# All four output copies on ScalarE, and sixteen conditionals side by side, in a one-core decoder layer with a mixture of experts

## The chip, the cores and the metric

The kernel runs on one core of a Trainium2 chip. The metric is the time of one execution on the device in microseconds. Before the change the median of three executions is 1791.59 us (1791.45 to 1797.37).

## The reference

One decoder layer for 256 prompt tokens and 8 sample tokens (264 rows of 2048 fp32 values): an input projection, retention heads and sparse attention heads, an output projection, a layer norm, a mixture of experts (32 experts, two for each token), a second layer norm. The change touches the mixture of experts, which in the reference is:

```python
gate = p_grp * p_top / p_top.sum(-1, keepdims=True)
eid = (grp[:, None] * EXPERTS_PER_GROUP + i_top).reshape(-1)
...
def expert_block(args):
    xb, e = args
    hb = jax.nn.silu(xb @ w_gate[e]) * (xb @ w_up[e])
    return hb @ w_down[e]
...
y = yb.reshape(-1, d)[dest] * gate.reshape(-1)[order][:, None].astype(xt.dtype)
return jnp.zeros_like(xt).at[tok].add(y).reshape(shp)
```

`w_gate` and `w_up` are 2048x512 for each expert, `w_down` is 512x2048, all fp32: 12 MB of weights for each expert.

## The kernel before

Three phases follow each other: `phase_f` (projections, prompt mixer), `phase_s` (sample mixer) and `phase_m` (output projection, layer norm, router, experts, last layer norm). Each is written engine by engine; what an engine does stands in a fixed order, and semaphores join the engines.

In `phase_m` the experts' work is cut into blocks of BS = 32 token slots. NB = 34 blocks are static: one for each expert, and a second one for each of the two fullest experts (N_WIDE = 2), so experts 2 and 3 in order have two blocks each. SyncE streams the weights through a ring of 17 slots of 1 MB, 12 slots for each expert, in the order in which the router listed the experts; a slot is filled again once TensorE has counted up `used`.

For a block b TensorE gathers the 32 token rows with one-hot matmuls (`gather`, L1854), turns them (`turn`, L1861), computes gate and up (`hidden`, L1880), turns the hidden values (L1890) and multiplies by `w_down` (`down`, L1902) into bank 4 of PSUM, four strips of 32 partitions x 512 columns. ScalarE copies strips 0 and 1 to the tile `ye` and counts `d_ye` (L1478); VectorE copies strips 2 and 3 and counts `d_yv` (L1684). `down` of the next block, and every matmul that reads `ye`, waits for both. Four blocks fill `ye`; then `combine` scatters them back to the tokens (L1911) and VectorE adds the sums (L1692).

An expert with more slots in use than its static blocks hold gets overflow blocks. There can be up to NOVER = 16; how many there are is only known on the chip. After the static blocks each of SyncE, ScalarE, VectorE and TensorE loads that number into a register (`extra`, L1387) and runs `over(0)`: one conditional, whose body is the work of overflow block 0 and, inside it, the conditional of block 1, and so on 16 deep. When the number is 0, one branch passes all 16 bodies. The profiled execution has no overflow block: each line of the static blocks has exactly the count of 34 blocks.

Behind the conditionals TensorE combines the last two blocks (L1911, 12 calls), VectorE adds them (L1772) and computes the last layer norm, and ScalarE writes the output.

Of the kernel before, what the change touches and what calls it, by code (L numbers as in the profile page):

```python
# [38 lines left out]
CHUNK = 512  # L39
# [6 lines left out]
BS = 32  # L46
NOVER = 2 * T // BS
N_FIRST, N_WIDE = 2, 2
NB = NE + N_WIDE
N_GROUP = -(-NB // 4)  # L50
# [1238 lines left out]
def phase_m(nc, a, o, m, sem):  # L1289


    arena, ps, xt = m.arena, m.ps, m.xt
# [38 lines left out]
    ye = big(D)  # L1331
# [4 lines left out]

    names = (
        "c_in c_x0 c_x1 c_x2 c_x3 c_gbt c_gb c_bcol c_gw c_cols c_diag c_spread c_hp c_tr c_rows_in c_lt c_lt_in c_mv c_std c_h c_lg c_gx c_sub c_exp c_e c_cum c_order c_idx "
        "used d_sel d_gath d_xg d_xt d_xm d_xs d_gu d_sil d_hb d_ht d_hs d_dn d_ye d_yv d_turn d_turned d_comb d_add d_ln d_ln_free o_code o_eq f_ln f_comb f_add f_mv f_std f_o f_st ")
    S = {n: sem(n) for n in names.split()}  # L1340
    full = m.full
    fills = [0] * NSLOT
# [26 lines left out]
    n_units = 12  # L1369
# [6 lines left out]
    def down_done(b):  # L1376
        if b in held:
            return S["d_dn"], held.index(b) + 1
        return S["used"], n_wo + 12 * (position[b] if b < NB else NE + b - NB) + 12
# [3 lines left out]
    with nc.Block() as block:  # L1383
# [5 lines left out]
        @block.sync  # L1389
        def _(sp):  # L1390
            def weights(s, eid, j):
                if j < 8:
                    src = (wg, wu)[j % 2][eid, :, 4 * (j // 2):4 * (j // 2) + 4, :]
                    sp.dma_start(ring[:, s].rearrange("p (k f) -> p k f", k=4), src).then_inc(full[s], 16)  # L1394
                else:
                    sp.dma_start(ring[:, s], wd[eid, :, j - 8, :]).then_inc(full[s], 16)  # L1396

            for c in range(N_EARLY, n_wo):
                project_in(sp, a, m, c)
            for e in range(NE):  # L1400
                eid = e
                if e == N_FIRST:
                    sp.wait_ge(S["c_order"], 1)
                if e >= N_FIRST:
                    eid = sp.value_load(m.order[0:1, e - N_FIRST:e - N_FIRST + 1], min_val=0, max_val=NE - 1)
                for j in range(12):
                    c = n_wo + 12 * e + j
                    if c >= NSLOT:
                        sp.wait_ge(S["used"], c - NSLOT + 1)
                    weights(chunk_slot(e, j)[0], eid, j)  # L1410
            for k, name in enumerate(("ln2_g", "ln2_b")):
                sp.wait_ge(S["used"], n_wo + 12 * NE + k - NSLOT + 1)
                sp.dma_start(ln2[k], a[name].broadcast_to([P, D])).then_inc(S["f_ln"], 16)
            n_over = extra(sp)

            def over(i):
                with sp.If(n_over > i):
                    eid = sp.value_load(m.over[0:1, i:i + 1], min_val=0, max_val=NE - 1)
                    for j in range(12):
                        s, _, free = over_slot(12 * i + j)  # L1420
                        sp.wait_ge(S["used"], free)
                        weights(s, eid, j)
                    if i + 1 < NOVER:
                        over(i + 1)

            over(0)
            sp.wait_ge(S["f_st"], 48)

        @block.scalar
        def _(act):  # L1430
# [43 lines left out]

            def outputs(b, first):
                act.wait_ge(*down_done(b))
                for n in (0, 1):
                    last = A.copy(ye[first:first + BS, n * CHUNK:(n + 1) * CHUNK], ps[BS * n:BS * n + BS, 4, :])  # L1478
                last.then_inc(S["d_ye"], 1)

# [13 lines left out]
                    act.wait_ge(S["c_idx"], 1)  # L1494
                outputs(b, BS * (b % 4))
            n_over = extra(act)

            def over(i):
                with act.If(n_over > i):
                    gathered(NB + i)  # L1500
                    gates_turned(N_GROUP + i, 64, BS)
                    hidden(NB + i)
                    hidden_turned(NB + i)
                    act.wait_ge(S["d_comb"], n_units * (N_GROUP - 1 + i))
                    outputs(NB + i, 64)
                    if i + 1 < NOVER:
                        over(i + 1)

            over(0)
            for t, (_, n) in enumerate(TOK):  # L1510
                act.wait_ge(S["f_mv"], t + 1)
                _, R = acc[t]
# [7 lines left out]
        def _(v):  # L1520
# [10 lines left out]
            for j in (0, 1):  # L1531
                last = v.tensor_scalar(diag[0:n_lg, j], ident[0:n_lg, 0:n_lg], cols[0:n_lg, j:j + 1], None, ALU.mult)
# [20 lines left out]
            for t, (_, n) in enumerate(TOK):  # L1553
                last = v.bn_aggr(agg[0:n, t, :], stats[0:n, t].rearrange("p a b -> p (a b)"))
# [123 lines left out]
                v.wait_ge(S["d_sil"], b + 1)  # L1678
                v.tensor_tensor(hb[64:P, :], hb[64:P, :], ps[64:P, 0, 0:2 * P], ALU.mult).then_inc(S["d_hb"], 1)  # L1679

            def outputs(b, first):
                v.wait_ge(*down_done(b))
                for n in (2, 3):
                    last = v.tensor_copy(ye[first:first + BS, n * CHUNK:(n + 1) * CHUNK], ps[BS * n:BS * n + BS, 4, :])  # L1684
                last.then_inc(S["d_yv"], 1)

            def add_outputs(n):
                for u in range(n_units):
                    out, R = acc[u // 4]
# [48 lines left out]
            for b in range(NB):  # L1738
                if b in (2, 4):
                    residual(b // 2 - 1)  # L1740
                hidden(b)
                if b + 1 < NB:
                    turned(b + 1)
                if b % 4 == 2 and b // 4 + 1 < N_GROUP:
                    v.wait_ge(S["d_turn"], b // 4 + 1)
                    select(code, P * (b // 4 + 1), 0, P)
                if b % 4 == 0 and b:
                    add_outputs(b // 4 - 1)
                outputs(b, BS * (b % 4))
            n_over = extra(v)  # L1750

            def over(i):
                with v.If(n_over > i):
                    v.wait_ge(S["d_turn"], N_GROUP + i)
                    v.wait_ge(S["d_gath"], NB + i)
                    select(ov_code, BS * i, 64, BS, i)
                    turned(NB + i)
                    hidden(NB + i)
                    v.wait_ge(S["d_comb"], n_units * (N_GROUP - 1 + i))
                    outputs(NB + i, 64)  # L1760
                    add_outputs(N_GROUP - 1 + i)
                    if i + 1 < NOVER:
                        over(i + 1)

            over(0)

            v.wait_ge(S["f_ln"], 32)
            for t, (out, R) in enumerate(acc):
# [17 lines left out]
        def _(pe):  # L1786
# [106 lines left out]
            def down(b, slots, release):  # L1893
                pe.wait_ge(S["d_hs"], b + 1)
                if b:
                    pe.wait_ge(S["d_ye"], b)
                    pe.wait_ge(S["d_yv"], b)
                for f in range(4):
                    s, filled = slots[f]
                    pe.wait_ge(full[s], filled)  # L1900
                    for n in range(4):
                        last = pe.matmul(ps[BS * n:BS * n + BS, 4, :], hs[:, f % 2, f // 2, :], ring[:, s, n * CHUNK:(n + 1) * CHUNK],  # L1902
                                         start=(f == 0), stop=(f == 3))
                    if release:
                        last.then_inc(S["used"], 1)
                if not release:
                    last.then_inc(S["d_dn"], 1)
# [5 lines left out]

            def combine(n, n_ye, n_turned, rows):
                pe.wait_ge(S["d_ye"], n_ye)
                pe.wait_ge(S["d_yv"], n_ye)
                pe.wait_ge(S["d_turned"], n_turned)
                for u in range(n_units):
                    if n_units * n + u >= 3:
                        pe.wait_ge(S["d_add"], n_units * n + u - 2)  # L1920
                    unit(u, rows, 5 + u % 3).then_inc(S["d_comb"], 1)
# [20 lines left out]
                    combine(b // 4 - 1, b, b // 4, slice(0, P))  # L1942
                down(b, slots[8:12], ends_position[b])
            n_over = extra(pe)

            def over(i):
                with pe.If(n_over > i):
                    slots = [over_slot(12 * i + j)[0:2] for j in range(12)]
                    pe.wait_ge(S["d_sel"], N_GROUP + i + 1)
                    gather(NB + i, 64)  # L1950
                    pe.wait_ge(S["d_add"], n_units * (N_GROUP - 1 + i))
                    pe.wait_ge(S["d_turned"], N_GROUP + i)
                    turn_gates(64, BS)
                    turn(NB + i)
                    hidden(NB + i, slots[0:8], True)
                    turn_hidden(NB + i)
                    down(NB + i, slots[8:12], True)
                    combine(N_GROUP - 1 + i, NB + i + 1, N_GROUP + i + 1, slice(64, 96))
                    pe.wait_ge(S["d_add"], n_units * (N_GROUP + i))
                    if i + 1 < NOVER:  # L1960
                        over(i + 1)

            over(0)
            pe.wait_ge(S["d_ye"], NB)
            pe.wait_ge(S["d_yv"], NB)
            pe.wait_ge(S["d_turned"], N_GROUP)
            pe.wait_ge(S["d_add"], n_units * (N_GROUP - 1))
            for u in range(n_units):
# [99 lines left out]
```

## Time and profile before

| | |
|---|---|
| median of three executions | 1791.59 us |
| profiled execution | 1791.59 us |
| its span, first to last instruction | 1789.8 us |
| static blocks, from the first gather to the last down matmul | 791.75 to 1744.1 us |
| last combine, layer norm and output | 1747.6 to 1789.8 us |
| TensorE busy | 1493.3 us (83%) |
| VectorE busy | 625.1 us (35%) |
| ScalarE busy | 230.4 us (13%) |
| mean rate of all DMA | 334 GB/s |

Times in a row are counted from the first instruction of the span. A busy time in a row is what the engine spent in the group of instructions, the time behind the bar is how long it stood idle just before them, with what ended the idle time. "PEld" is TensorE's weight load, "PEq", "PEldq", "ACTq", "DVEq" and "SPq" are the instruction queues of the engines, in which branches, waits and DMA issues are recorded that don't count as busy.

### The profile page before, as it was taken

Reading aid. Unit: us, or ns where it says so; the run is one execution under the profiler, and the core shown is the slowest. Engines: PE = TensorE matmul, PEld = TensorE weight load, DVE = VectorE, ACT = ScalarE, POOL = GpSimd, SP = SyncE. Lnnn points to the kernel's source line nnn. Section 1 sums busy time; section 2 is a strip of 40 time slices with the busy share of each in tenths; the row PEclk is TensorE's granted clock in tenths of the full one; section 3 lists DMA queues with packets and bytes.
Section 4 is the critical chain, followed back from the end, with each engine's and each line's share of the span. In section 5 each row is a group of like instructions: output and inputs, shape, how many; then the busy total and the mean of one; then the engine's idle time right before and its main releaser. Section 6 shows DMA issues by size and latency. Waiting matters only on the chain.

```text
span 1789.8 us, 25216 instructions
## 1 busy us (share of the span) xinstructions
PE 1493.3 (83%) x10680; PEld 864.5 (48%) x10680; DVE 625.1 (35%) x1278; ACT 230.4 (13%) x550; POOL 70.3 (4%) x88
## 2 busy tenths in 40 slices
PE   3999999999797999949997867778769677787684
PEld 2787788888675577723332322323223223232231
DVE  0654476687554111164531312122203121122026
ACT  0012311201263100021110100000101000001000
POOL 2110000110110000000000000000000000000000
PEclk9999999999899899968998988989879788888895
DMA  9996377896799899409989999999999999999991
GB/s 280 303 301 194 105 260 245 265 296 210 293 366 391 306 281 323 141 29 419 419 361 419 420 419 420 418 420 419 419 419 419 419 419 420 418 420 418 420 386 53
DMA packets 236255, 597.41 MB, mean 334 GB/s; under 512 B 13984, under 2 KB 173280, under 8 KB 179808
## 3 DMA queue, kind: packets, MB, share of 16 engines
q1 hardware_dynamic: 216320, 499.22, 73.8%
q0 software_dynamic: 9792, 75.57, 10.8%
q10 hardware_dynamic: 10024, 20.94, 3.2%
q8 instruction: 87, 1.43, 0.3%
q14 instruction: 32, 0.26, 0.0%
HBM read 586.63 MB, written 17.48 MB: 338 GB/s over the span
## 4 chain that ended last, share of the span: by engine, by line
DMA 34%; PE 26%; DVE 2%; SPq 2%; issue 1%; ACT 0%; ACTq 0%; DVEq 0%
DMA arena<-in_w_up 32%; PE ps L1880 6%; PE ps L1825 6%; PE ps L1911 5%; PE ps L1854 4%; PE ps L1902 3%; DMA arena<-in_w_down 2%; SPq L1394 1%; PE ps L1816 0%; PE ps L1861 0%; ACT arena L1461 0%; DVE arena L1782 0%; DVE arena L1783 0%; DMA arena<-in_b_r 0%; SPq L1396 0%
## 5 line engine op out<-in xcount | busy, mean ns | idle before, releaser
L1880 PE MATMUL ps<-arena 128*32 128x256 f32 x4352 | 320.6, 442 | 172.7 <-DMA arena<-in_w_up 171.2
L638 PE MATMUL ps<-arena 128*128 128x264 f32 x1664 | 383.9, 389 | 29.1 <-DMA arena<-in_w_in 29.1
L638 PEld LDWEIGHTS ps<-arena 128*128 128x128 f32 x1664 | 313.7, 191 | 83.1 <-issue 27.3
L1880 PEld LDWEIGHTS ps<-arena 128*32 128x32 f32 x4352 | 169.3, 123 | 325.7 <-issue 271.6
L1854 PE MATMUL ps<-arena 128*32 128x512 f32 (+1 forms) x816 | 187.4, 1029 | 10.7 <-DVE arena L1664 10.7
L1679 DVE TENSOR_TENSOR arena<-arena,ps 64x256 f32<-64x256 f32 x34 | 14.4, 424 | 422.9 <-ACT arena L1465 422.8
L1902 PE MATMUL ps<-arena 128*32 128x512 f32 x1088 | 158.7, 689 | 3.0 <-DMA arena<-in_w_down 3.0
L1825 PE MATMUL ps<-arena 128*128 128x264 f32 x512 | 120.9, 394 | 1.4 <-PEq L2019 1.4
L1911 PE MATMUL ps<-arena,keep 128*128 128x512 f32 (+3 forms) x216 | 113.9, 687 | 3.6 <-issue 3.6
L1825 PEld LDWEIGHTS ps<-arena 128*128 128x128 f32 x512 | 96.8, 192 | 23.8 <-issue 7.8
L1673 DVE TENSOR_TENSOR arena<-ps,arena 128x512 f32<-128x512 f32 x34 | 23.5, 692 | 193.9 <-PE ps L1861 193.9
L1854 PEld LDWEIGHTS ps<-arena 128*32 128x32 f32 (+1 forms) x816 | 29.8, 120 | 120.6 <-issue 106.5
L1902 PEld LDWEIGHTS ps<-arena 128*32 128x32 f32 x1088 | 41.5, 124 | 88.1 <-issue 82.2
L1684 DVE COPY arena<-ps 32x512 f32<-32x512 f32 x68 | 47.0, 691 | 85.4 <-PE ps L1902 84.5
L555 DVE TENSOR_TENSOR arena<-arena 128x2048 f32<-128x2048 f32 x32 | 73.4, 2293 | 9.6 <-DMA arena<-in_cmp_k,arena 5.8
L557 DVE TENSOR_TENSOR arena<-arena 128x1024 f32<-128x1024 f32 (+2 forms) x96 | 75.0, 781 | 3.3
L1692 DVE TENSOR_TENSOR arena<-arena,ps 128x512 f32<-128x512 f32 (+1 forms) x96 | 65.5, 686 | 20.6 <-PE ps L1911 20.5
L1911 PEld LDWEIGHTS ps<-arena,keep 128*128 128x128 f32 (+3 forms) x216 | 37.7, 181 | 70.4 <-issue 62.2
L1478 ACT COPY arena<-ps 32x512 f32<-32x512 f32 x68 | 39.1, 575 | 252.5 <-PE ps L1902 252.1
L1465 ACT ACTIVATE arena<-ps 64x256 f32<-64x256 f32 x34 | 12.8, 376 | 442.3 <-PE ps L1880 442.3
L1142 PE MATMUL ps<-arena 128*128 128x128 f32 x320 | 44.1, 293 | 2.5 <-ACT arena L978 2.5
L978 ACT COPY arena<-ps 128x512 f32<-128x512 f32 x80 | 41.0, 601 | 27.2 <-PE ps L1142 27.1
(405 smaller groups left out, 1026.1 us busy)
## 6 DMA issues: line engine op xcount, KB each, us to landing
arena<-in_w_gate SPq DMA_DIRECT2D x128, 1024.0 KB, 26.7
arena<-in_w_up SPq DMA_DIRECT2D x128, 1024.0 KB, 27.0
arena<-in_w_down SPq DMA_DIRECT2D x128, 1024.0 KB, 27.0
arena<-in_w_in SPq DMA_DIRECT2D x52, 1024.0 KB, 6.9
arena<-in_w_o SPq DMA_DIRECT2D x16, 1024.0 KB, 11.6
arena<-in_w_cmp_k POOLq DMA_DIRECT2D x8, 512.0 KB, 8.1
arena<-in_w_cmp_v POOLq DMA_DIRECT2D x8, 512.0 KB, 6.8
arena<-in_win_k SPq DMA_DIRECT2D x8, 512.0 KB, 6.6
```

The lines of the kernel that those rows point to most:

```text
L555: done.link(v.tensor_tensor(x4, x4, wsl[:, u // 2 % 2].unsqueeze(2).broadcast_to([P, 8, KV, DH]), ALU.mult))
L557: done.link(v.tensor_tensor(rows[:, 0:w], rows[:, 0:w], rows[:, w:2 * w], ALU.add))
L638: last = pe.matmul(ps[:, n % 2, 0:T], ring[:, n % FRONT_SLOTS, k, :], x[:, k, :], start=(k == 0), stop=(k == KT - 1))
L978: A.copy(keys_t[:, i % 2, c], ps[:, 5 + n % 3, :]).then_inc(S["s_keys"], 1)
L1142: last = pe.transpose(ps[:, 5 + n % 3, j * P:(j + 1) * P], rows[:, kv * DH:(kv + 1) * DH], ident)
L1684: last = v.tensor_copy(ye[first:first + BS, n * CHUNK:(n + 1) * CHUNK], ps[BS * n:BS * n + BS, 4, :])
L1692: v.tensor_tensor(out[:, cols], out[:, cols], ps[R, 5 + u % 3, :], ALU.add).then_inc(S["d_add"], 1)
L1825: last = pe.matmul(ps[:, n % 2, 0:T], ring[:, PLACE[n], k * P:(k + 1) * P], xt[:, k, :], start=(k == 0), stop=(k == KT - 1))
L1854: last = pe.matmul(ps[BS * q:BS * q + BS, 2, :].rearrange("p (a c) -> p a c", a=4), pick[0:n, t, at:at + BS], h_by_k[t][:, 4 * q:4 * q + 4 ...
L1880: last = pe.matmul(ps[BS * q:BS * q + BS, 0, 0:CHUNK // 2], xs[:, kk * 4 + i, :], ring[:, s, at:at + CHUNK // 2], start=(k == 0), stop=(k ...
L1902: last = pe.matmul(ps[BS * n:BS * n + BS, 4, :], hs[:, f % 2, f // 2, :], ring[:, s, n * CHUNK:(n + 1) * CHUNK], start=(f == 0), stop=(f = ...
L1911: return pe.matmul(ps[acc[u // 4][1], bank, :], sel_t[rows, t0:t0 + n], ye[rows, u % 4 * CHUNK:(u % 4 + 1) * CHUNK], start=True, stop=True)
```

## The change

It does two things. `outputs` of VectorE goes, with the semaphore `d_yv` and all waits for it, and ScalarE copies all four strips. And the recursion `over(0)` becomes a plain loop: 16 conditionals that stand one behind the other, each with the body of one overflow block, on all four engines.

```diff
@@ scalar
             def outputs(b, first):
                 act.wait_ge(*down_done(b))
-                for n in (0, 1):
+                for n in range(4):
                     last = A.copy(ye[first:first + BS, n * CHUNK:(n + 1) * CHUNK], ps[BS * n:BS * n + BS, 4, :])
                 last.then_inc(S["d_ye"], 1)
@@ vector
-            def outputs(b, first):
-                v.wait_ge(*down_done(b))
-                for n in (2, 3):
-                    last = v.tensor_copy(ye[first:first + BS, n * CHUNK:(n + 1) * CHUNK], ps[BS * n:BS * n + BS, 4, :])
-                last.then_inc(S["d_yv"], 1)
...
-                outputs(b, BS * (b % 4))
@@ tensor, in down(b); the same in combine and before the last combine
                 if b:
                     pe.wait_ge(S["d_ye"], b)
-                    pe.wait_ge(S["d_yv"], b)
@@ tensor; sync, scalar and vector alike
-            def over(i):
+            for i in range(NOVER):
                 with pe.If(n_over > i):
                     slots = [over_slot(12 * i + j)[0:2] for j in range(12)]
...
                     pe.wait_ge(S["d_add"], n_units * (N_GROUP + i))
-                    if i + 1 < NOVER:
-                        over(i + 1)
-
-            over(0)
             pe.wait_ge(S["d_ye"], NB)
-            pe.wait_ge(S["d_yv"], NB)
```

On TensorE, behind the last static block (its `down` is the row with x16), before the change: the branch L1947 stands at the head of each body, and the bodies follow each other with nothing between them.

```order
L1902 MATMUL ps<-arena 32x512 x16
L1387 TENSOR_LOAD keep
L1387 ISA x2
L1947 COMPARE_AND_BRANCH
L1854 MATMUL ps<-arena 32x512 x12
L1866 MATMUL ps<-keep,arena 32x128 x2
L1866 MATMUL ps<-keep,arena 32x8
L1861 MATMUL ps<-keep,arena 128x128 x4
L1880 MATMUL ps<-arena 32x256 x64
L1890 MATMUL ps<-keep,arena 128x64 x2
```

After the change, the end of the first body and the head of the second at the same place (the lines have other numbers: L1920 is the conditional, L1886 the combine).

```order
L1877 MATMUL ps<-arena 32x512 x16
L1886 MATMUL ps<-arena,keep 128x512 x8
L1886 MATMUL ps<-arena,keep 8x512 x4
L1920 UNCONDITIONAL_BRANCH
L1920 COMPARE_AND_BRANCH
L1830 MATMUL ps<-arena 32x512 x12
```

A body is 113 matmul calls in both. The target of a compare-and-branch was the end of all 16 bodies; now it is the next compare-and-branch, behind one body, so 16 of them are executed one after the other where there was one.

On ScalarE, the last static block before the change:

```order
L1465 ACTIVATE arena<-ps 64x256
L1469 COPY arena<-ps 128x128
L1473 COPY keep<-ps 64x264
L1478 COPY arena<-ps 32x512 x2
L1387 TENSOR_LOAD keep
```

and after it:

```order
L1460 ACTIVATE arena<-ps 64x256
L1464 COPY arena<-ps 128x128
L1468 COPY keep<-ps 64x264
L1473 COPY arena<-ps 32x512 x4
L1387 TENSOR_LOAD keep
```

Two more copies stand at the end of each block; nothing else of ScalarE's order moves. VectorE's two copies at that place are gone, so behind its product L1679 of the last block it comes to its conditionals at once.

## Rows read from the trace of the kernel before

**Rows 1.** The page: span, TensorE's share, and 40 slices of the span.
```profile
span 1789.8 us, 25216 instructions
PEclk9999999999899899968998988989879788888895
GB/s 280 303 301 194 105 260 245 265 296 210 293 366 391 306 281 323 141 29 419 419 361 419 420 419 420 418 420 419 419 419 419 419 419 420 418 420 418 420 386 53
```
**Rows 2.** The page's costliest groups: TensorE's and the two output copies.
```profile
L1880 PE MATMUL ps<-arena 128*32 128x256 f32 x4352 | 320.6, 442 | 172.7 <-DMA arena<-in_w_up 171.2
L1902 PE MATMUL ps<-arena 128*32 128x512 f32 x1088 | 158.7, 689 | 3.0 <-DMA arena<-in_w_down 3.0
L1684 DVE COPY arena<-ps 32x512 f32<-32x512 f32 x68 | 47.0, 691 | 85.4 <-PE ps L1902 84.5
L1478 ACT COPY arena<-ps 32x512 f32<-32x512 f32 x68 | 39.1, 575 | 252.5 <-PE ps L1902 252.1
```
**Rows 3.** The chain that ended last: start us, us, what.
```profile
1715.22 26.93 DMA arena<-in_w_down
...
1742.19 1.98 PE ps L1902 x8
...
1745.01 0.59 DVE arena L1684
1745.60 2.08 issue
1747.68 20.92 PE ps L1911 x24
```
**Rows 4.** Timeline of TensorE, ScalarE, VectorE, 921 to 935 us: start, us, what, idle before.
```profile
921.29 1.16 ACT L1478 COPY arena<-ps 32x512 f32<-32x512 f32 x2 [3.22 <-PE ps L1902]
928.23 0.38 ACT L1465 ACTIVATE arena<-ps 64x256 f32<-64x256 f32 x1 [5.77 <-PE ps L1880]
934.67 3.64 PE L1902 MATMUL ps<-arena 128*32 128x512 f32 x32
```
**Rows 5.** Timeline of the end.
```profile
1734.75 0.42 DVE L1679 TENSOR_TENSOR arena<-arena,ps 64x256 f32<-64x256 f32 x1 [6.90 <-ACT arena L1465]
1744.20 1.16 ACT L1478 COPY arena<-ps 32x512 f32<-32x512 f32 x2 [7.76 <-PE ps L1902]
1745.49 1.28 ACT L1513 ACT_TABLE_LOAD   x1
1747.65 0.50 PEld L1911 LDWEIGHTS ps<-arena,keep 64*128 64x128 f32 x2 [5.26 <-issue]
1749.83 0.69 DVE L1772 TENSOR_TENSOR arena<-arena,ps 128x512 f32<-128x512 f32 x1 [4.24 <-PE ps L1911]
1758.52 0.29 ACT L1513 ACTIVATE arena<-arena,keep 128x1 f32<-128x1 f32 x1 [11.74 <-DVE arena L1778]
```
**Rows 6.** The branches, one line each: duration ns min/median/max, first and last start.
```profile
L1947 PEldq COMPARE_BRANCH  x1: 4337/4337/4337, 1743.1 to 1743.1; - x1
L1499 ACTq COMPARE_BRANCH  x1: 50/50/50, 1745.0 to 1745.0; - x1
L1753 DVEq COMPARE_BRANCH  x1: 76/76/76, 1745.1 to 1745.1; - x1
```
**Rows 7.** DMA of 1743 to 1746, 1744.7 to 1744.9, 1747.5 to 1748.0, 1748 to 1748.1 us.
```profile
q8 instruction: 1, 0.02, 2.1%
...
q8 instruction: 1, 0.02, 32.0%
...
DMA packets 0, 0.00 MB, mean 0 GB/s; under 512 B 0, under 2 KB 0, under 8 KB 0
...
q8 instruction: 1, 0.02, 65.4%
```
**Rows 8.** DMA queues of the whole span: packets, MB, share of 16 engines.
```profile
q8 instruction: 87, 1.43, 0.3%
q14 instruction: 32, 0.26, 0.0%
```
**Rows 9.** Groups of TensorE's instructions in the 34 static blocks.
```profile
L1854 PE MATMUL ps<-arena 128*32 128x512 f32 (+1 forms) x816 | 187.4, 1029 | 10.7 <-DVE arena L1664 10.7
L1911 PE MATMUL ps<-arena,keep 128*128 128x512 f32 (+3 forms) x216 | 113.9, 687 | 3.6 <-issue 3.6
L1861 PE MATMUL ps<-keep,arena 128*128 128x128 f32 x136 | 24.5, 307 | 15.1 <-ACT arena L1461 15.1
```
**Rows 10.** Windows: us, busy us (instructions) by engine, clock, DMA share, GB/s.
```profile
1747.60:1769.00 21.40, 20.91 (x24) 6.03 (x24) 13.07 (x22) 0.59 (x2) 0.00 (x0) 0.50 0.01 2
```

More of the change, by code:

```diff
@@ L1338, in phase_m @@
         "c_in c_x0 c_x1 c_x2 c_x3 c_gbt c_gb c_bcol c_gw c_cols c_diag c_spread c_hp c_tr c_rows_in c_lt c_lt_in c_mv c_std c_h c_lg c_gx c_sub c_exp c_e c_cum c_order c_idx "
-        "used d_sel d_gath d_xg d_xt d_xm d_xs d_gu d_sil d_hb d_ht d_hs d_dn d_ye d_yv d_turn d_turned d_comb d_add d_ln d_ln_free o_code o_eq f_ln f_comb f_add f_mv f_std f_o f_st ")
+        "used d_sel d_gath d_xg d_xt d_xm d_xs d_gu d_sil d_hb d_ht d_hs d_dn d_ye d_turn d_turned d_comb d_add d_ln d_ln_free o_code o_eq f_ln f_comb f_add f_mv f_std f_o f_st ")
     S = {n: sem(n) for n in names.split()}
@@ L1496, in _ @@
             n_over = extra(act)
-            def over(i):
+            for i in range(NOVER):
                 with act.If(n_over > i):
@@ L1505, in over @@
                     outputs(NB + i, 64)
-                    if i + 1 < NOVER:
-                        over(i + 1)
-            over(0)
             for t, (_, n) in enumerate(TOK):
@@ L1748, in _ @@
                     add_outputs(b // 4 - 1)
-                outputs(b, BS * (b % 4))
             n_over = extra(v)
-            def over(i):
+            for i in range(NOVER):
                 with v.If(n_over > i):
@@ L1758, in over @@
                     hidden(NB + i)
-                    v.wait_ge(S["d_comb"], n_units * (N_GROUP - 1 + i))
-                    outputs(NB + i, 64)
                     add_outputs(N_GROUP - 1 + i)
-                    if i + 1 < NOVER:
-                        over(i + 1)
-            over(0)
             v.wait_ge(S["f_ln"], 32)
@@ L1915, in combine @@
                 pe.wait_ge(S["d_ye"], n_ye)
-                pe.wait_ge(S["d_yv"], n_ye)
                 pe.wait_ge(S["d_turned"], n_turned)
@@ L1944, in _ @@
             n_over = extra(pe)
-            def over(i):
+            for i in range(NOVER):
                 with pe.If(n_over > i):
@@ L1959, in over @@
                     pe.wait_ge(S["d_add"], n_units * (N_GROUP + i))
-                    if i + 1 < NOVER:
-                        over(i + 1)
-            over(0)
             pe.wait_ge(S["d_ye"], NB)
-            pe.wait_ge(S["d_yv"], NB)
             pe.wait_ge(S["d_turned"], N_GROUP)
```

## The prediction

> **What bounds the kernel now.** I read the slices first: from about 800 us to the end of the experts the DMA moves 418 to 420 GB/s in nearly every slice, and only the last slices fall [rows 1]. The groups say the same: TensorE's gate and up matmuls stood idle for 172.7 us, 171.2 of them for weights [rows 2]. So the expert phase goes at the rate at which weights arrive, and work on ScalarE or VectorE inside it is free as long as it ends before TensorE needs it. Then I read the chain of waits at its end: last weights, last down matmuls (until 1744.2), two VectorE copies (until 1745.60), then 2.08 us called "issue", in which TensorE waited for no engine or transfer, then its last combine at 1747.68 [rows 3]. From there to the end nothing overlaps with weights any more: each us by which that combine starts later is a us of the kernel.
>
> What TensorE did in those 2.08 us stands in its queue: the branch that passes the 16 overflow bodies starts at 1743.1 and takes 4.337 us, to 1747.42 [rows 6]; the first weight load of the combine follows at 1747.65 [rows 5]. So that branch, not the copies, already ends the wait today. What it waited for is instruction code: queue q8 brings one packet between 1744.7 and 1744.9, the only one from 1743 to 1746 [rows 7]. Its share there, 2.1% of 16 engines over 3 us, is 1.01 us of transfer. q8 brought 87 packets with 1.43 MB, q14 32 with 0.26 MB [rows 8]; together 1.69 MB for 25216 instructions [rows 1], 67 B each, and 85% of it is q8, as TensorE has 85% of the instructions. So q8 is TensorE's code, in pages of 16.4 KB, some 250 instructions. No packet starts between 1747.5 and 1748.0, the next does in 1748.0 to 1748.1 and lasts 65.4% of 16 times 0.1 us, 1.05 us [rows 7]: once TensorE has landed, the page behind the landing page is fetched.
>
> **The copies.** ScalarE gets 68 more copies of 0.575 us (39 us), VectorE loses 68 of 0.691 us (47 us) [rows 2]. In a block the copies now take 4 x 0.575 = 2.3 us instead of 1.4. A usual block: copies from 921.29, ScalarE's next instruction at 928.23, the next down matmul, which waits for them, at 934.67 [rows 4]. The extra 1.15 us fit into 5.8 us of ScalarE's idle time and 12 us before TensorE asks. Cost 0; if that cover were gone it would be 0.9 us for each block, 31 us in all, but the bank and ScalarE are free here. VectorE's saved time is worth nothing either, since it waits for others. In the last block the copies end at 1744.20 + 2.3 = 1746.5 instead of 1745.60. Alone that is still hidden behind the branch that ends at 1747.42. Cost 0.
>
> **The conditionals.** SyncE's have nothing behind them but the final wait. ScalarE's body is 8 instructions before, 10 after; VectorE's 36 before, 34 after. ScalarE's single branch took 0.05 us, and its next instruction followed at 1745.49 [rows 5, 6]. Both engines now execute 16 branches, but ScalarE is not wanted before 1758.52 and VectorE, which comes to them at about 1735.2 behind L1679, not before 1749.83 [rows 5]. If each of VectorE's 34 x 16 = 544 instructions' pages cost it a fetch as dear as TensorE's, that is about three pages, 13 us: hidden. Cost 0.
>
> TensorE's are the change. How far is a jump? The static blocks show it by 34: L1880 128 matmuls, L1902 32 [rows 2], L1854 24, L1861 4, and L1911 216 / 9 combines = 24 [rows 9], with 5 of L1866 and L1890: 217 matmuls, as many weight loads, 8 waits and 2 branches, 444 instructions or 1.8 pages. Sixteen bodies are 28 pages. The one old branch fetched its target and cost 4.34 us. Each of 16 new ones goes 1.8 pages on: about 12 land two pages on, about 4 on the next page.
> - 12 jumps two pages on. The page behind the last landing page is the only one under way, and not the one wanted; I take the 4.34 us of the row for each: 52.1 us.
> - 4 jumps onto the next page. The first finds it there, since TensorE was running towards it: 0.1 us. For the others it is just being fetched: 0.65 us from landing to the packet (1747.42 to 1748.07), 1.05 us of transfer, and 1.6 us from the packet's end to execution (1744.8 + 1.0 to 1747.42), 3.3 us each, 9.9 us.
>
> Together 62.1 us from 1743.1, so TensorE leaves them at 1805.2 and the combine starts at 1805.4 instead of 1747.65: 57.8 us later. Behind it nothing changes: the granted clock is already 0.50 there (the 1.2 GHz level) [rows 10], so the longer idle time can't slow the combine further, and its 21 us and the 21 us behind it stay. The profiled execution took 1791.59 us, span 1789.8, which is the median too: 1791.6 + 57.8 = 1849.4 us.
>
> Bounds of this case: below, 3.3 us for each of the 12 (1.1 us of the row's 4.34 lie before the running matmuls ended at 1744.2, and may be a wait for them) and nothing for the next page: 39.6 us, +35. Above, 16 jumps at 4.34 + 1.05 us, each behind the transfer of the page it doesn't want: 86 us, +82. I take the row's own 4.34.
>
> The Trainium skill ("Runtime: NRT & Kernel Launch", Instruction fetch mechanics) says that a taken branch whose target lies outside the two pages at hand makes the engine wait for a fetch. The packet at 1744.8 within the branch agrees [rows 6, 7]. By that rule most of the new jumps miss.
>
> **Rivals.**
> 1. More code is held than two pages. If eight pages are, every jump lands on held code, and only the streaming of 28 pages is left: 21 packets back to back at 1.03 us are 21.6 us, plus 3.3 us for the last; the combine starts at about 1768, +20 us, 1812 (with nothing held at the start +28). For it: the row shows one jump over 28 pages, so it can't tell two pages from eight. Against it: after landing one packet came, not several [rows 7]. The same section of the Trainium skill gives TensorE 128 KiB of instruction memory, eight such pages; no row here shows its depth.
> 2. Jump and prefetch don't overlap: each of the 12 first waits out the 3.3 us of the unwanted page, 7.6 us each, 91.7 + 9.9 = 102 us, +97, 1889. Nothing speaks for it but that one queue carries both.
> 3. The other side, not slower: a short jump is as cheap as ScalarE's, 0.05 us [rows 6], because the code is held or streamed far enough. Sixteen of them end by 1744.2. Then the copies decide: they end at 1746.5, and with the 0.23 us between branch and weight load the combine starts at 1746.7, 0.9 us earlier: 1790.7 us. It decides as long as the 16 jumps take under 3.4 us, 0.21 us each. ScalarE's jump went over 16 x 8 = 128 instructions, half a page of TensorE's. Against it: TensorE's goes 1.8 pages. The Trainium skill ("Advanced Engine Details and Errata", Control Flow Timing) gives about 108 ns for a compare-and-branch, which would make 1.7 us of 16.
>
> **How the numbers follow.** Main case, a fetch for nearly every jump: 0.58, own range 1827 to 1873, predicted 1849. Rival 1: 0.17. Rival 2: 0.10. Rival 3: 0.12. The rest, 0.03, is a gain from somewhere that I don't see. The range goes from 1810, to hold rival 1, to 1880, past the main case: that leaves rivals 2 and 3 out, about 2 in 10. This kernel's measurements can tell 0.5% (9 us) from no change; rival 3 is "same", rival 1 and above "slower": faster 0.02, same 0.12, slower 0.86.
>
> **What would show it.** Right: 16 branch records on TensorE between 1743 and about 1805 us, most of 4 to 5 us, with some 25 q8 packets there; the combine's 24 matmuls still 20.9 us long and the expert phase unchanged at 420 GB/s; four copies on ScalarE ending near 1746.5 with nobody waiting. Rival 1 shows as branches of about 1 us and packets back to back, rival 3 as branches under 0.2 us and the copies L1473 as what the combine waits for. The forecast is wrong if the expert phase itself gets longer, or if VectorE or ScalarE come late out of their own conditionals.

## The result

The changed kernel takes 1861.21 us (median of four executions, 1859.26 to 1865.76), the kernel before in the same session 1794.48 us (1791.45 to 1798.53). The ratio is 1.0375, with a 95% interval of 1.0341 to 1.0407: 66.7 us slower. The forecast was 1849.4 us, +57.8, with a range of 1810 to 1880.

The profiled execution of the changed kernel took 1857.28 us. From its page: the span, TensorE's clock and the DMA rate in 40 slices, the code queues, and three groups (columns as in [rows 1, 2, 8, 9]).

```profile
span 1855.5 us, 25235 instructions
...
PEclk9999999999888899799998889888898898878755
...
GB/s 280 304 280 200 120 287 236 246 270 240 328 385 347 317 332 183 68 294 418 336 419 419 420 418 420 418 419 420 418 419 419 419 419 419 419 419 419 241 6 48
...
q8 instruction: 112, 1.84, 0.5%
q14 instruction: 36, 0.29, 0.0%
...
L1856 PE MATMUL ps<-arena 128*32 128x256 f32 x4352 | 318.7, 439 | 176.9 <-DMA arena<-in_w_up 175.3
...
L1886 PE MATMUL ps<-arena,keep 128*128 128x512 f32 (+3 forms) x216 | 111.6, 676 | 68.6 <-issue 68.6
...
L1473 ACT COPY arena<-ps 32x512 f32<-32x512 f32 x136 | 78.3, 576 | 254.6 <-PE ps L1877 253.3
```

Beside [rows 1, 2] the expert phase is as before: 418 to 420 GB/s, and the same wait for weights, 175.3 us instead of 171.2. What is new are a slice of 241 GB/s and one of 6 behind it, the 68.6 us of "issue" ahead of the combine L1886 (3.6 us in [rows 9]), and 25 more packets of TensorE's code, 1.84 MB instead of the 1.43 of [rows 8]. ScalarE has its 136 copies, 78.3 us, and stands idle ahead of them as long as before, 254.6 us.

The chain that ended last, from the last weights on, answers [rows 3]:

```profile
1715.87 26.91 DMA arena<-in_w_down
...
1742.82 1.98 PE ps L1877 x8
...
1746.58 0.59 ACT arena L1473
1747.17 66.21 issue
1813.38 20.92 PE ps L1886 x24
```

The last copies end at 1747.17, and nothing that the profile shows as work releases the combine: it starts at 1813.38, where it was 1747.68. That is 65.70 us later, and the span is 65.7 us longer. The last down matmuls themselves start 0.63 us later than in [rows 3] (1742.82 instead of 1742.19); the other 65.1 us lie between them and the last combine. TensorE's queue shows what fills it (one row for the line, then single ones of its 16 records in the order of time; ns min/median/max, start us):

```profile
L1920 PEldq COMPARE_BRANCH  x16: 384/4724/5712, 1743.8 to 1809.7; - x16
...
L1920 PEldq COMPARE_BRANCH  x1: 384/384/384, 1743.8 to 1743.8; - x1
...
L1920 PEldq COMPARE_BRANCH  x1: 5712/5712/5712, 1744.2 to 1744.2; - x1
...
L1920 PEldq COMPARE_BRANCH  x1: 4743/4743/4743, 1754.8 to 1754.8; - x1
...
L1920 PEldq COMPARE_BRANCH  x1: 3567/3567/3567, 1759.6 to 1759.6; - x1
```

Sixteen branches where [rows 6] has one, back to back from 1743.8 to 1813.2. Read one by one: one of 0.38 us, four of 3.04 to 3.57 (mean 3.40) and eleven of 4.64 to 5.71 (mean 4.96), together 68.5 us. The stretches of the changed kernel (us, busy us and instructions of PE, PEld, DVE, ACT, POOL, clock, DMA share, GB/s) show that TensorE and VectorE do nothing else meanwhile and ScalarE only its copies, and that the combine goes at the same clock of 0.50 as in [rows 10], in the same 20.91 us:

```profile
1744.80:1813.30 68.50, 0.00 (x0) 0.00 (x0) 0.00 (x0) 3.59 (x5) 0.00 (x0) 0.50 0.05 12
1813.30:1834.30 21.00, 20.91 (x24) 6.06 (x24) 12.71 (x21) 0.59 (x2) 0.00 (x0) 0.50 0.00 1
```

### The profile page after: what moved, and what is told of

Read it like the earlier page. It is cut to its first block, busy times and chain, and to the rows that moved or that the text cites. A ratio compares the mean times of both kernels' runs of the same rounds, so it can differ in the third digit from the quotient of the medians.

```text
span 1855.5 us, 25235 instructions
## 1 busy us (share of the span) xinstructions
PE 1498.6 (81%) x10680; PEld 874.5 (47%) x10680; DVE 577.6 (31%) x1210; ACT 270.3 (15%) x618; POOL 69.9 (4%) x88
## 3 DMA queue, kind: packets, MB, share of 16 engines
q8 instruction: 112, 1.84, 0.5%
## 4 chain that ended last, share of the span: by engine, by line
DMA 30%; PE 25%; issue 4%; SPq 4%; DVE 2%; ACT 1%; ACTq 0%; DVEq 0%
DMA arena<-in_w_up 28%; PE ps L1856 7%; PE ps L1801 6%; PE ps L1886 5%; PE ps L1830 4%; SPq L1394 3%; PE ps L1877 3%; DMA arena<-in_w_down 1%; SPq L1396 1%; PE ps L1837 1%; PE ps L1792 0%; ACT arena L1456 0%; DVE arena L1758 0%; DVE arena L1759 0%; DMA arena<-in_b_r 0%
## 5 line engine op out<-in xcount | busy, mean ns | idle before, releaser
L1856 PE MATMUL ps<-arena 128*32 128x256 f32 x4352 | 318.7, 439 | 176.9 <-DMA arena<-in_w_up 175.3
L1886 PE MATMUL ps<-arena,keep 128*128 128x512 f32 (+3 forms) x216 | 111.6, 676 | 68.6 <-issue 68.6
L1877 PE MATMUL ps<-arena 128*32 128x512 f32 x1088 | 162.6, 701 | 3.0 <-DMA arena<-in_w_down 3.0
L1473 ACT COPY arena<-ps 32x512 f32<-32x512 f32 x136 | 78.3, 576 | 254.6 <-PE ps L1877 253.3
L1886 PEld LDWEIGHTS ps<-arena,keep 128*128 128x128 f32 (+3 forms) x216 | 37.2, 179 | 134.6 <-issue 124.9
L1142 PE MATMUL ps<-arena 128*128 128x128 f32 x320 | 48.5, 315 | 2.2 <-ACT arena L978 2.2
L978 ACT COPY arena<-ps 128x512 f32<-128x512 f32 x80 | 41.9, 604 | 29.8 <-PE ps L1142 29.7
L1456 ACT COPY arena<-ps 128x512 f32<-128x512 f32 x34 | 19.9, 585 | 178.4 <-PE ps L1830 178.4
```

What stands on the lines that cost most here:

```text
L1142: last = pe.transpose(ps[:, 5 + n % 3, j * P:(j + 1) * P], rows[:, kv * DH:(kv + 1) * DH], ident)
L1856: last = pe.matmul(ps[BS * q:BS * q + BS, 0, 0:CHUNK // 2], xs[:, kk * 4 + i, :], ring[:, s, at:at + CHUNK // 2], start=(k == 0), stop=(k ...
L1886: return pe.matmul(ps[acc[u // 4][1], bank, :], sel_t[rows, t0:t0 + n], ye[rows, u % 4 * CHUNK:(u % 4 + 1) * CHUNK], start=True, stop=True)
```

## The experiments

The theory was the forecast's: TensorE's 16 taken branches each wait for a page of code. The rivals were the copies, another engine's conditionals, the amount of code passed, and a price for every branch whatever its length. No execution of any of these kernels had an overflow block.

**The copies alone.** Four copies on ScalarE, conditionals nested as before.

```diff
-                for n in (0, 1):
+                for n in range(4):
                     last = A.copy(ye[first:first + BS, n * CHUNK:(n + 1) * CHUNK], ps[BS * n:BS * n + BS, 4, :])
...
```

VectorE's `outputs` and `d_yv` go as in the change itself.

> Only the copies change: ScalarE copies all four strips, the conditionals stay nested. Theory (TensorE's branches cost the time): no difference that can be measured, within 0.3% of before; the last copies end about 0.9 us later, still behind the one branch of 4.3 us, and the combine starts at most 0.1 us later behind the last down matmul. Rival (the copies hold TensorE up in every block): up to 34 x 0.9 = 31 us slower, or the whole 66 us.

Measured: 1793.76 us beside 1793.97 us, ratio 0.9997 (0.9978 to 1.0016). The timeline of its end (start, us, what, idle before):

```profile
1747.21 1.94 PE L1892 MATMUL ps<-arena 128*32 128x512 f32 x8 [1.44 <-DMA arena<-in_w_down]
1749.22 2.35 ACT L1478 COPY arena<-ps 32x512 f32<-32x512 f32 x4 [7.76 <-PE ps L1892]
...
1752.44 2.04 PE L1901 MATMUL ps<-arena,keep 64*128 64x512 f32 x2 [3.29 <-ACT arena L1478]
```

The four copies take 2.35 us and end at 1751.57; the combine starts 0.87 us behind them, when its one branch (4.17 us) is over, and 3.29 us behind the down matmuls, no later than the 3.56 us of before. By the times the copies cost nothing that an interval of -4 to +3 us can show, and by the chain they hold up nothing.

**The conditionals alone.** All four engines side by side, copies two and two.

```diff
-            def over(i):
+            for i in range(NOVER):
                 with pe.If(n_over > i):
...
-                    if i + 1 < NOVER:
-                        over(i + 1)
-
-            over(0)
```

> Only the conditionals change: 16 side by side on all four engines, output copies two and two as before. Theory: the whole loss, 62 to 70 us over before (3.5 to 3.9%), with 16 branch records on TensorE that sum to 68 us. Rival (copies): 35 us or less.

Measured: 1859.95 us, ratio 1.0369 (1.0345 to 1.0392), +66.0 us: the whole loss. Its chain has "1745.76 70.28 issue" between the last VectorE copy and the combine. Its branches sum to 71.6 us, 68 expected; here even the first one missed its page (4.16 us).

**Only TensorE's side by side, and only the others'.** The same edit on one engine, or on the three others.

> Only TensorE's conditionals stand side by side; SyncE, ScalarE and VectorE keep theirs nested. Theory: the whole loss, 62 to 70 us, branches sum to 66 to 70 us. Rival (another engine comes late out of its own conditionals, or the engines' code fetches hinder each other): clearly less than 60 us.

> The reverse: SyncE, ScalarE and VectorE side by side, TensorE nested. Theory: no loss, within 8 us of before; VectorE and ScalarE leave their conditionals by about 1749 us of the span, before TensorE's first sums come. Rival: several us to tens of us slower.

Measured: 1861.92 us for TensorE alone, +68 us, branches 72.1 us in sum, a little over the 66 to 70 expected. With the others side by side and TensorE nested 1795.09 us, +1.1 us, one branch record of 4.41 us. Each is a single execution, and those of the kernel before lie between 1792.53 and 1801.94 us: that can't tell 1 us from none, but it can tell 68. One expectation missed in the second run: VectorE was to be out of its conditionals by 1749 us. Its branches, its first sums behind them, and TensorE's combine:

```profile
L1742 DVEq COMPARE_BRANCH  x16: 56/56/76, 1748.6 to 1757.3; - x16
...
1757.57 2.48 DVE L1757 TENSOR_TENSOR arena<-arena,ps 128x512 f32<-128x512 f32 x4 [8.53 <-PE ps L1896]
...
1751.20 20.92 PE ps L1896 x24
```

With two copies still on VectorE it comes to its conditionals only behind them, and its first sum starts 6.4 us behind the combine, where it was 2.2 us [rows 3, 5]. It makes that up with four sums in a row; the combine takes its 20.92 us all the same. In the changed kernel VectorE's 16 branches start between 1736.3 and 1747.3 us and ScalarE's between 1745.6 and 1748.2, so both are out over 65 us before they are wanted. The loss is TensorE's alone.

**The distance of a jump: pairs.** Eight conditionals side by side on TensorE, a second one nested in each.

```diff
-                    if i + 1 < NOVER:
+                    if (i + 1) % 2:
                         over(i + 1)
 
-            over(0)
+            for i in range(0, NOVER, 2):
+                over(i)
```

> TensorE has 8 conditionals side by side, each with a second one nested in it: 8 jumps of 3.5 pages instead of 16 of 1.8, the same 28 pages passed in all. Theory (price by the jump): 8 branch records of 4.3 to 5.7 us, about 39 us in all, 33 to 38 us over before. Rival (price by the code passed, as if it were streamed): the same 68 us as with 16, 60 us or more over before, 8 records of 8 to 9 us.

Measured, in one execution: 1825.67 us beside 1792.66, +33.0 us. The branch line of this kernel:

```profile
L1947 PEldq COMPARE_BRANCH  x8: 3947/4848/5018, 1743.3 to 1776.6; - x8
```

Eight records, 37.8 us in sum. The same 28 pages are passed, at half the price: the cost goes with the jumps, not with the code between them.

**Short bodies.** TensorE's 16 conditionals side by side, as when they alone were; their bodies leave out the gate and up matmuls of an overflow block (which isn't executed, but would be wrong without them).

```diff
                     turn(NB + i)
-                    hidden(NB + i, slots[0:8], True)
                     turn_hidden(NB + i)
```

> TensorE has 16 conditionals side by side whose bodies leave out the gate and up matmuls of the overflow blocks (no overflow block is executed in these runs, so only the length of a jump changes): 188 instructions or 0.74 page instead of 1.8. Theory (price by the page that isn't there yet): about 4 branches stay in their page and take 0.1 to 0.4 us, about 12 land on the next page and take 3.0 to 3.6 us each, one of them less since its page is there; 33 to 40 us in all, about 32 us over before. Rival (price by the branch, whatever its length): 16 of 4.3 to 5 us, 66 us over before.

Measured, in one execution: 1823.84 us, +31.2 us. The line, and three of its records that follow each other:

```profile
L1946 PEldq COMPARE_BRANCH  x16: 217/2974/3648, 1746.0 to 1779.4; - x16
...
L1946 PEldq COMPARE_BRANCH  x3: 219/3017/3077, 1750.5 to 1753.9; - x3
```

Six records of 0.22 to 0.49 us and ten of 2.7 to 3.6 us, 32.7 us in sum. I had expected four and twelve. The median of all 16 is 2.97 us where it was 4.72, and the cheapest 0.22: there is no fixed price of a branch; within a page it is short, onto the next page, right behind a landing, 3.1 us.

**Time between the jumps.** The full bodies again, TensorE's alone side by side, and four register loads ahead of each conditional but the first.

```diff
             for i in range(NOVER):
+                for _ in range(4 if i else 0):
+                    pe.value_load(m.over[0:1, NOVER:NOVER + 1], min_val=0, max_val=NOVER)
                 with pe.If(n_over > i):
```

> TensorE's 16 conditionals side by side with full bodies; ahead of each but the first stand four register loads, about 0.87 us each, 3.5 us, 52 us in all. Theory (a jump right behind a landing collides with the fetch of the page behind it, and pays the wait for it): by then that page is there, so jumps to the next page fall from 3.4 us to under 0.5 us and those two pages on from 4.96 us to the single branch's 4.3 us; branch records sum to 45 to 51 us instead of 68.5, total about 97 us over before. Rival (a jump costs what it costs, whatever is under way): the records keep 68 us, total about 117 us over before.

Measured, in one execution: 1876.28 us, +83.6 us; the loads took 2.6 us for each conditional, not 3.5, so the total is lower than the 97 us expected. The branch records are what was asked:

```profile
L1948 PEldq COMPARE_BRANCH  x16: 439/3465/4272, 1746.4 to 1831.4; - x16
...
L1948 PEldq COMPARE_BRANCH  x2: 439/2032/3624, 1781.6 to 1784.6; - x2
```

Their sum fell from 72.1 us (the same layout without loads, the run with only TensorE's side by side) to 45.8. Four jumps onto the next page take 0.44 to 0.86 us instead of a mean of 3.33, and eleven two pages on take 3.33 to 3.85, mean 3.55, instead of 4.95; I had expected 4.3 for these. So the 4.95 us of a jump right behind a landing are put together from two things: a miss costs 3.55 us on its own, and 1.4 us more are paid because the page behind the landing page is fetched at the same time. The forecast's 4.34 us was neither of the two. The packets show it. Of the changed kernel, 1749.97 to 1754.83 us, the length of one jump:

```profile
q8 instruction: 2, 0.03, 4.5%
```

and of the kernel with the loads, 1757 to 1763 us:

```profile
q8 instruction: 2, 0.03, 2.2%
```

4.5% of 16 engines over 4.86 us are 3.5 us for two packets, 1.75 each; 2.2% over 6 us are 2.1 us, 1.06 each, as the single one of [rows 7]. The wanted page doesn't wait for the other one, its transfer takes longer. Its packet alone, in the changed kernel from 1755.8 to 1756 (branch at 1754.85) and with the loads from 1763.7 to 1763.9 (branch at 1762.82):

```profile
q8 instruction: 1, 0.02, 72.5%
...
q8 instruction: 1, 0.02, 36.6%
```

These are 2.32 and 1.17 us for the same 16 KB. Over the eleven jumps of each run the wanted packet starts 1.13 and 1.01 us behind its branch and lasts 2.21 and 1.12 us.

**An outer conditional.** The changed kernel, with all 16 inside one more.

```diff
+            with pe.If(n_over > 0):
-            for i in range(NOVER):
+                for i in range(NOVER):
-                with pe.If(n_over > i):
+                    with pe.If(n_over > i):
...
```

> The changed kernel with all four copies on ScalarE and the 16 conditionals side by side, but on each engine inside one outer conditional (any overflow block at all). Theory: the loss is gone, within 0.3% of before, TensorE has one branch record of about 4.3 us. Rival (the layout of the code, not the branches executed, costs the time): it stays at 60 us or more.

Measured: 1794.35 us beside 1792.66, ratio 1.0005 (0.9991 to 1.0018). One branch record of 4.06 us. Code of nearly the same layout, one jump: the loss is gone. What costs the time is the branches executed, not where the code lies.

**The single branch, later.** The kernel before with four register loads ahead of TensorE's one branch.

> The kernel before with four register loads on TensorE ahead of its one branch, so that the branch starts about 2.6 us later, when the last down matmuls have ended. It asks why the single branch took 4.34 us and the spaced ones of two pages only 3.55 us. Theory a (the branch's record holds a wait for the matmuls still running): it falls to 3.4 to 3.7 us. Theory b (the length of the jump, 28 pages instead of 1.8, or the other traffic): it stays at 4.1 to 4.4 us. Total 1 to 3 us over before in both.

Measured, in one execution: 3.75 us instead of 4.34, just over the edge of theory a's 3.4 to 3.7. The total is 1799.5 us beside 1795.05, 4.5 us more where 1 to 3 were expected; from the last landing of weights to the combine it is 7.6 us (1747.95 to 1755.51) instead of 5.5 [rows 3], so 2.0 us of it are the loads'.

```profile
L1947 PEldq COMPARE_BRANCH  x1: 3750/3750/3750, 1751.4 to 1751.4; - x1
```

So about 0.6 us of the old record went with the later start. It lies ahead of the fetch: in the kernel before the code packet starts 1.7 us behind the branch (1743.1, packet at 1744.8 [rows 6, 7]), here 1.0 us (1751.44, packet at 1752.41), and from the packet's end to the landing it is 1.6 us in both. Whether the fetch waited for the running matmuls or for the last other traffic, this run doesn't tell apart; the next one bears on it. What is left of the record is within the 3.33 to 3.85 us of a jump of two pages, though this one goes over 28: no cost of distance shows.

**The branch ahead of the last down matmuls.** If the branch is what the last combine waits for already before the change, it should be taken where TensorE waits for weights.

```diff
-                down(b, slots[8:12], ends_position[b])
+                if b + 1 < NB:
+                    down(b, slots[8:12], ends_position[b])
             n_over = extra(pe)
...
                 with pe.If(n_over > i):
+                    if i == 0:
+                        down(NB - 1, last_slots, True)
...
             over(0)
+            with pe.If(n_over < 1):
+                down(NB - 1, last_slots, True)
```

> The kernel before, but TensorE comes to its conditional ahead of the last block's down matmuls instead of behind them: those stand once inside the conditional (for overflow) and once behind it in a conditional of the opposite sign, which is entered without a jump. Theory: the branch record of 4 us falls into the wait for the last w_down weights, which TensorE has anyway, and the last combine starts within 0.2 us of VectorE's last output copy instead of 2.1 us behind it: 2.0 us faster, 0.11%, which the chain shows and the times hardly can. Rival (the code fetch is slowed by the weight transfers, or the branch waits for something else): the branch record gets longer than the wait that covers it, and the combine starts no earlier.

Measured: 1791.93 us beside 1795.05, ratio 0.9986 (0.9971 to 1.0001): no difference that can be told. The rival's mechanism is what the trace shows:

```profile
L1948 PEldq COMPARE_BRANCH  x1: 6157/6157/6157, 1731.3 to 1731.3; - x1
...
1737.90 6.46 PE L1902 MATMUL ps<-arena 128*32 128x512 f32 x32 [6.71 <-issue]
1744.42 1.16 ACT L1478 COPY arena<-ps 32x512 f32<-32x512 f32 x2 [12.83 <-PE ps L1902]
```

Among the weights' transfers the branch takes 6.16 us, and then all 32 down matmuls run in one piece of 6.46 us behind the "issue", where before only the last eight (1.98 us) were left behind the last weights [rows 3]. Most of them run at the slower clock: TensorE had stood idle for 6.7 us, and the clock, 1.00 for the first two of them, was 0.50 from then on. One stretch, with the columns of [rows 10]:

```profile
1737.90:1743.60 5.70, 5.70 (x28) 1.56 (x32) 0.00 (x0) 0.00 (x0) 0.00 (x0) 0.50 0.29 116
```

0.50 is the 1.2 GHz level; at 1.00 all 32 take 3.6 us, as the next run shows. The combine follows 1.6 us behind the down matmuls instead of 3.6, but these end 7.0 us behind the last landing of weights (1737.32) instead of 2.0. So the combine starts 8.6 us behind that landing instead of 5.5: what it gained, the down matmuls lost and more.

The longer branch answers in part what the run before left open. The DMA between the branch and its code packet (1731.3 to 1734.9), and the packet (1734.9 to 1735):

```profile
q1 hardware_dynamic: 155, 1.09, 73.0%
...
q8 instruction: 1, 0.02, 68.7%
```

The packet starts 3.7 us behind the branch and lasts 1.10 us, about as long as that of [rows 7]. TensorE's last matmul had ended at 1731.19, ahead of the branch, so it can't have been a wait for matmuls. What differs is the weights under way. That the 0.6 us of the single branch have the same cause is likely, and not shown.

**A block earlier.** The same edit, but ahead of the last block's gate and up matmuls: `block(NB - 1)` stands once in the conditional and once behind it.

```diff
+            for b in range(NB - 1):
+                block(b)
             n_over = extra(pe)
...
                 with pe.If(n_over > i):
+                    if i == 0:
+                        block(NB - 1)
...
             over(0)
+            with pe.If(n_over < 1):
+                block(NB - 1)
```

> As the run with TensorE's branch ahead of the last down matmuls, but a whole block earlier: the branch stands ahead of the last block's gate and up matmuls, and that block's work stands once inside the conditional and once behind it. In the earlier run the branch under full weight traffic took 6.16 us and the last down matmuls started only once all weights were there, so they cost 6.5 us behind the last landing instead of 2. Theory: a block earlier 6 us are made up by TensorE, which needs less time for a slot than the weights do (1.9 against 2.5 us); the down matmuls again end 2 us behind the last weights, and the combine starts 3.4 to 3.7 us behind the last landing of w_down instead of 5.5: 1.9 us or 0.1% faster than before. Rival: TensorE doesn't catch up, and the last down matmuls again run in one piece of over 3 us behind the last landing.

Measured: 1790.07 us beside 1795.16, ratio 0.9974 (0.9963 to 0.9985): by the ratio 4.7 us, 0.26% faster than the kernel before, where 1.9 us were expected, and the fastest of the set. Its chain:

```profile
1733.68 3.86 issue
1737.55 8.86 PE ps L1880 x128
...
1748.12 3.61 PE ps L1902 x32
...
1752.46 0.46 ACT arena L1478
1752.92 0.33 issue
1753.25 18.48 PE ps L1911 x24
```

The 2.08 us of "issue" ahead of the combine [rows 3] are 0.33 now; from the end of the down matmuls to the combine it is 1.56 us instead of 3.56. TensorE's stall of 3.86 us stands a block earlier and is nearly made up: 128 gate and up matmuls and 32 down matmuls run without a gap for weights, and the latter, in one piece of 3.61 us as the rival had it, end 2.3 us behind the last landing of weights (1749.37), before 2.0. So the combine starts 3.9 us behind that landing instead of 5.5, a gain of 1.7 us; 3.4 to 3.7 had been expected.

The combine itself gives more. It takes 18.48 us where it took 20.92 [rows 3], since its first 2.7 us go at the faster clock:

```profile
1753.20:1755.90 2.70, 2.65 (x6) 1.23 (x7) 0.30 (x1) 1.12 (x1) 0.00 (x0) 0.97 0.05 18
1755.90:1771.80 15.90, 15.82 (x19) 3.90 (x17) 12.27 (x22) 0.59 (x2) 0.00 (x0) 0.50 0.00 1
```

With TensorE's branches behind the last down matmuls the clock is 0.50 from the combine's start on [rows 10], and the combine takes 20.9 us: so it is in all eleven profiles of such kernels. Here TensorE had just run its 32 down matmuls without a gap at 1.00 and was idle for only 1.6 us. Together 1.7 and 2.4 us are 4.1 us, within the 2.7 to 6.6 of the times' interval; how often the clock stays up so long, one profile can't say. The profiled execution itself was a long one of its kind (1794.71 us): its weights land 7.2 us later than in [rows 3].

## Why the prediction was right, and where it was not

**What bounds the kernel.** Right: weights in the expert phase, and one branch of 4.34 us on TensorE, not the copies, ahead of the last combine. Two runs bear out that this branch was on the path: with the copies 0.9 us longer nothing changed, and with the branch taken a block earlier the gap between down matmuls and combine fell by 2.0 us.

**The copies.** Right at 0: ratio 0.9997. The last ones end at 1747.17, forecast 1746.5, with the down matmuls 0.6 us later in this execution.

**ScalarE's, VectorE's and SyncE's conditionals.** Right at 0: +1.1 us when they alone stand side by side, in one execution and within the spread. VectorE needed 11 us for its 16, forecast about 13. In the changed kernel it came to them early because its copies were gone, as the forecast had it.

**TensorE's conditionals.** The mechanism was right, the term 7 us too small: 62.1 us forecast, 69.4 measured from the first branch to the last landing. By parts:
- Two pages on, 12 at 4.34 us forecast, 11 at 4.96 measured: one fewer (-4.3 us), 0.62 us more each (+6.8 us). This is the step that failed. I took the record of a branch behind which nothing else was being fetched and wrote that the page under way was "not the one wanted", as if that were free. The spaced run shows that it costs 1.4 us of a jump; that the forecast was only 0.6 us too small for a jump is luck in part, since the single record was itself 0.6 to 0.8 us too large for a bare miss. The upper bound had the collision in it, at 1.05 us for each jump.
- Onto the next page, 3 at 3.3 us forecast, 4 at 3.40 measured (+3.7 us). The sum of packet delay, transfer and 1.6 us to execution was good to 0.1 us; the count was off by one.
- The first jump, 0.1 us forecast, 0.38 measured, and 15 gaps of 0.06 us between the records (+1.2 us). When TensorE's conditionals alone changed, and when all engines' did with the copies left as they were, even the first jump missed (4.38 and 4.16 us): where a jump lands depends on how the code falls into pages, which a row of the kernel before can't say.

Rival 1, a deep store of code, fell: with eight pages held the first several jumps would have been short, but only the first was, and the 26 packets in TensorE's stall came with the jumps, two for each of the eleven two pages on and one for each of the four onto the next page, not back to back. By the Trainium skill ("Runtime: NRT & Kernel Launch", Instruction fetch mechanics) a taken branch that leaves the two pages at hand waits for a fetch. The spaced run agrees: 0.44 to 0.86 us onto the page behind the landing page, once that is there, and 3.33 to 3.85 us onto the one after it. Rival 2, jump and prefetch one after the other, fell too: 7.6 us forecast for a jump, none took over 5.7. Rival 3, cheap short jumps, is true only inside a page (0.22 us) or onto a page that is there already; at 1.8 pages none but the first was cheap.

## What to carry to other kernels

Sixteen conditionals that are never entered are not free: each one executed is a taken branch. On TensorE, whose bodies here are 1.8 pages of code, each but the first cost 3.0 to 5.7 us; with bodies of 0.74 page ten of 16 still cost 2.7 to 3.6. VectorE, with 34 instructions in a body, was through all 16 in 11 us. Nest them or put one outer conditional around them, so that the usual case takes one jump. Place that jump where the engine can catch up afterwards: here a block ahead of the end (0.26% faster), not right ahead of the last down matmuls (no difference). Look at the clock too: in the profile more than half of what the better place gave came from the combine starting at the faster clock. To price such a change, read the branch records in the engine's queue and the packets of its code queue, and count the instructions of a body against the size of a page.

## What I had not expected of the hardware

A jump right behind another costs 1.4 us more than one that comes 2.6 us later (4.95 against 3.55 us). Two pages of code are then fetched at once, and the wanted one takes 2.21 instead of 1.12 us. The start of the fetch varies as well: the single branch took 3.75 us when it came 2.4 us behind TensorE's last matmul, 4.06 to 4.41 us with the last down matmuls still running (four kernels), and 6.15 us in both kernels that take it among the weights (271 and 412 GB/s during the branch), where its packet started 3.6 to 3.7 us behind it. No cost of distance shows: a jump over 28 pages took 3.75 us, jumps of two pages 3.33 to 3.85.
